# A hybrid decoder layer on eight cores: attention units of eight heads, and another place for scores, normalization and transposes

## The chip, the cores and the metric

The kernel runs on the 8 cores of one Trainium2 chip. Each core takes one prompt of 2048 tokens and 16 of the 128 decoding sequences with 8 new tokens each (2176 tokens), does the whole layer for them, and exchanges nothing with the others. The metric is the device time in microseconds of the slowest core. TensorE multiplies matrices into PSUM (8 banks of 512 float32 columns), VectorE and ScalarE work on the results, GpSimd and SyncE issue the DMA transfers.

## What is computed

```python
proj = x @ w_in                      # gb, gc, h, z_c, q, k, v, z_a, gate_c, gate_a
u = gc * h                           # gated convolution of width 3
y_c = silu(z_c) * gb * (w0*u[t-2] + w1*u[t-1] + w2*u[t])
s = q k^T / 8 - slope * delta        # window of 128 keys; 16 query heads, 4 key heads
m = max(max(s), sink)
p = exp(s - m) / (sum(exp(s - m)) + exp(sink - m))
y_a = silu(z_a) * (p v)
merged = sigmoid(gate_c) * (y_c @ w_conv_out) + sigmoid(gate_a) * (y_a @ w_attn_out)
y = layer_norm(alpha * x + merged @ w_out)
```

The key and value windows and the convolution state are outputs too. Of the ten projections, four belong to the convolution (gc, h, gb, z_c), in that order parts 0 to 3 below.

## The kernel before

Activations lie transposed, features on partitions and tokens along the free dimension, in bf16. The tokens are cut into five ranges of 512, 512, 512, 384 and 256 (`CUTS`, numbered 0 to 4; the last holds prompt tile 15 and the 128 decoding tokens), in 17 tiles of 128. `work_order` writes one list of work items by hand, and every engine walks through it in that order, doing its share of each item and waiting on semaphores for the others; so the list is the order of each queue.

The stages: keys, queries and values (`k`, `q`, `v`); then the convolution stage, 8 blocks (`c`, the channel blocks) by 5 ranges by 4 parts, each part being 16 matmuls of the range's width (item `("c", c, n, part)`, line 442); the attention gate (`z`, 8 blocks by 5 ranges); the merge (`d`, line 453 and 461); the output product with the layer norm (`e`, `la`, `lb`, `last`, line 481).

The convolution's items are: `cg` (ScalarE copies part 0), `cu` (VectorE multiplies it with part 1 into `ubuf`, L676), `ce` (ScalarE takes tanh of part 3, VectorE does three taps L688, L694, L700, the products with parts 3 and 2, L691 and L697, and the result into `YC`, L704). Part p writes bank p, and may start when the last reader of that bank is done.

All attention is woven into this stage. A unit is a tile, a pair of key heads `j` and two of the four query heads of each, so four heads and 68 units (`UNITS`); tile 0 has half the keys, tile 16 is the decoding tokens with their caches. A unit g passes through:

- `s`: four score matmuls (L375) into banks 4 and 5, two at a time on the halves of the array (64x128); VectorE adds the distances and finds the negated maximum, a row of 256 at a time (L640, four per unit); ScalarE takes four exponentials with their sums (L512);
- `n`: VectorE's reciprocal (L650) and four normalizations to bf16 (L655);
- `pt`: eight transposes on TensorE (L402) into bank 6, copied out by ScalarE (L522);
- `pv`: four value matmuls (L415, 128x64) into bank 7, copied into `QA` by ScalarE (L528).

Behind parts 0 and 2 come `n` of unit g-1, `pv` of unit g-3 and `s` of unit g; behind parts 1 and 3 comes `pt` of unit g-2 (in range 4 one unit only). Two buffers of scores, of transposed probabilities and of `ubuf` alternate.

Weights come through a ring of 8 slots (`RING`), one transfer of 128 x 2048 elements per 16-matmul weight block, issued by GpSimd when the item that last used the slot is done (`ring_load`, L781). The caches `ckt` and `cv` are loaded just before the ninth ring load. SyncE copies the old caches into the outputs `ks` and `vs` after eight units (`a_pv, 8`).

## Time and profile before

| | us |
|---|---|
| median of 3 runs (lowest to highest) | 1828.3 (1828.17 to 1882.04) |
| the profiled execution, whole | 1828.7 |
| its span, slowest core | 1827.2 |
| spans of the eight cores | 1825.8 to 1827.2 |
| TensorE busy | 1796.1 (98%) |
| VectorE busy | 717.5 (39%) |
| ScalarE busy | 457.2 (25%) |
| granted TensorE clock, mean of a core | 0.998 |

The span runs from a core's first to its last instruction. Busy times are sums over instructions, in which the modelled end of a pipelined matmul is counted once. In the rows, a time in brackets is idle time of the engine before the first instruction of the row, with the engine and line that ended it; PE is TensorE, PEld its weight loads, DVE VectorE, ACT ScalarE, POOL GpSimd, SP SyncE.

### The profile page before, as it was taken

How to read it: one execution, taken by the hardware profiler on the slowest of the kernel's cores; microseconds unless marked ns; L12 is line 12 of the kernel's file. 1: busy time of each engine (PE TensorE's matmuls, PEld its weight loads, DVE VectorE, ACT ScalarE, POOL GpSimd, SP SyncE). 2: the span in 40 equal slices, each digit the busy share in tenths (PEclk: the TensorE clock that was granted, in tenths of full speed). 3: DMA queues.
4: the chain of work that ended last, by engine and by line, in shares of the span. 5: the costliest groups of instructions: out<-in, count | busy, mean ns of one | idle time of the engine just before them, and what ended most of it. 6: DMA issues, size and time to landing. Idle time of an engine off the chain costs nothing.

```text
span 1827.2 us, 29485 instructions; the slowest of 8 cores (1825.8 to 1827.2 us)
## 1 busy us (share of the span) xinstructions
PE 1796.1 (98%) x10384; PEld 944.2 (52%) x10384; DVE 717.5 (39%) x1854; ACT 457.2 (25%) x1124; POOL 164.3 (9%) x191
## 2 busy tenths in 40 slices
PE   5999999999999999999999999999999999999997
PEld 2465654554554555555444444456655555544443
DVE  0000376766766666444222121222222222246766
ACT  0111244554555554111111111111111111004321
POOL 3000000000000000000000000000000000004432
PEclk9999999999999999999999999999999999999999
DMA  9940525302302202322245444446444444476733
GB/s 145 169 78 1 90 40 110 48 17 32 48 8 41 47 1 48 55 41 35 50 83 84 73 70 75 83 75 105 72 66 69 70 70 70 100 166 204 222 127 115
DMA packets 41276, 141.76 MB, mean 78 GB/s; under 512 B 5872, under 2 KB 9456, under 8 KB 38128
## 3 DMA queue, kind: packets, MB, share of 16 engines
q0 software_dynamic: 27440, 97.36, 33.1%
q1 hardware_dynamic: 13696, 42.51, 7.9%
q8 instruction: 90, 1.47, 0.3%
q14 instruction: 50, 0.41, 0.1%
HBM read 218.72 MB, written 22.42 MB: 132 GB/s over the span
## 4 chain that ended last, share of the span: by engine, by line
PE 98%; DMA 1%; DVE 0%; issue 0%; POOL 0%; DVEq 0%; ACT 0%; ACTq 0%; POOLq 0%
PE ps L442 26%; PE ps L453 26%; PE ps L348 14%; PE ps L461 13%; PE ps L481 13%; PE ps L358 2%; PE ps L402 2%; DMA RING<-w 1%; PE ps L415 1%; PE ps L375 1%; PE ps L320 1%; POOL XT L785 0%; DVE RING L757 0%; PE ps L390 0%; PE ps L384 0%
## 5 line engine op out<-in xcount | busy, mean ns | idle before, releaser
L442 PE MATMUL ps<-XT,RING 128*128 128x512 bf16 (+2 forms) x2560 | 494.2, 347 | 0.0
L453 PE MATMUL ps<-XT,RING 128*128 128x512 bf16 (+2 forms) x2560 | 483.7, 347 | 0.0
L453 PEld LDWEIGHTS ps<-XT,RING 128*128 128x128 bf16 x2560 | 250.5, 98 | 220.1
L442 PEld LDWEIGHTS ps<-XT,RING 128*128 128x128 bf16 x2560 | 241.8, 98 | 207.5 <-issue 13.2
L720 DVE SCALAR_TENSOR_TENSOR SCR<-SCR,ps 128x512 f32<-128x512 f32 (+2 forms) x80 | 48.6, 608 | 481.4 <-PE ps L461 481.4
L781 POOL DMA_DIRECT2D RING<-w x140 | 74.5, 539 | 1256.9 <-PE ps L442 533.9
L348 PE MATMUL ps<-XT,RING 128*128 128x512 bf16 (+2 forms) x768 | 147.6, 355 | 20.4 <-DMA RING<-w 13.8
L512 ACT ACTIVATE SCR<-SCR,nm 128x257 f32<-128x257 f32 (+1 forms) x272 | 133.9, 494 | 93.6 <-DVE nm L640 86.9
L570 ACT ACTIVATE SCR<-ps 128x512 f32<-128x512 f32 (+2 forms) x80 | 42.7, 534 | 426.1 <-PE ps L453 426.1
L640 DVE CUSTOM_DVE_ANT_0 SCR<-ps,negd,nsnk 128x256 f32<-128x256 f32 (+1 forms) x256 | 106.6, 472 | 61.9 <-PE ps L375 56.9
L461 PE MATMUL ps<-QA,RING 128*128 128x512 bf16 (+2 forms) x640 | 130.7, 347 | 0.0
L461 PE MATMUL ps<-YC,RING 128*128 128x512 bf16 (+2 forms) x640 | 130.7, 347 | 0.0
L348 PEld LDWEIGHTS ps<-XT,RING 128*128 128x128 bf16 x768 | 75.8, 99 | 91.2 <-issue 29.8
L348 PE MATMUL ps<-XT,YC 128*128 128x512 bf16 (+2 forms) x608 | 111.6, 345 | 0.0
L461 PEld LDWEIGHTS ps<-QA,RING 128*128 128x128 bf16 x640 | 62.6, 98 | 55.0
L461 PEld LDWEIGHTS ps<-YC,RING 128*128 128x128 bf16 x640 | 62.6, 98 | 55.0
L572 ACT ACTIVATE SCR<-ps 128x512 f32<-128x512 f32 (+2 forms) x80 | 42.7, 533 | 192.6 <-PE ps L453 192.6
L830 POOL TENSOR_TENSOR RING<-RING,SCR 128x2048 f32<-128x2048 f32 x16 | 72.5, 4530 | 149.5 <-DVE RING L752 149.5
L348 PEld LDWEIGHTS ps<-XT,YC 128*128 128x128 bf16 x608 | 59.5, 98 | 50.9
L612 DVE TENSOR_SCALAR QA<-ps,qscale_sb 128x512 bf16<-128x512 f32 (+2 forms) x20 | 13.4, 671 | 180.8 <-PE ps L348 164.3
L655 DVE TENSOR_SCALAR SCR<-SCR,rden 128x256 bf16<-128x256 f32 (+1 forms) x272 | 76.7, 345 | 12.0 <-DVE rden L650 11.8
L724 DVE SCALAR_TENSOR_TENSOR SCR<-SCR,ps 128x512 f32<-128x512 f32 (+2 forms) x80 | 48.6, 608 | 69.4 <-PE ps L461 69.4
(125 smaller groups left out, 1373.9 us busy)
## 6 DMA issues: line engine op xcount, KB each, us to landing
RING<-w POOLq DMA_DIRECT2D x140, 512.0 KB, 6.5
y<-RING SPq DMA_DIRECT2D x16, 1024.0 KB, 4.9
XT<-x SPq DMA_DIRECT2D x18, 512.0 KB, 5.7
XT<-xt POOLq DMA_DIRECT2D x8, 512.0 KB, 24.5
YC<-w POOLq DMA_DIRECT2D x8, 512.0 KB, 44.4
YC<-x SPq DMA_DIRECT2D x16, 256.0 KB, 6.5
QA<-x SPq DMA_DIRECT2D x16, 256.0 KB, 6.6
XT<-wo POOLq DMA_DIRECT2D x2, 2048.0 KB, 31.3
```

The costliest lines, as they stand in the source:

```text
L348: ins = e.matmul(bank(b)[:, 0:w], lhsT=wv[:, kc, :], rhs=xv[:, kc, :], start=kc == 0, stop=kc == 15)
L442: ins = e.matmul(bank(b)[:, 0:w], lhsT=slot(i)[:, kc, :], rhs=xcut(n)[:, kc, :], start=kc == 0, stop=kc == 15)
L453: ins = e.matmul(bank(b)[:, 0:w], lhsT=slot(i)[:, kc, :], rhs=xcut(n)[:, kc, :], start=kc == 0, stop=kc == 15)
L461: ins = e.matmul(bank(b)[:, 0:w], lhsT=slot(i)[:, 8 * (part - 2) + kc, :], rhs=src[:, kc, o:o + w], start=kc == 0, stop=kc == 7)
L481: ins = e.matmul(bank(b), lhsT=merged(n, kc)[:, off:off + 128], rhs=rhs, start=kc == 0, stop=kc == 15)
L512: e.activation(out=tbuf[k][:, i, lo:257], in_=tbuf[k][:, i, lo:257], func=AF.Exp, scale=-1.0, bias=nm[:, k, i:i + 1], accum_out=den[:, k, ...
L640: e.tensor_tensor_reduce(out=tbuf[k][:, i, lo:256], in0=S, in1=negd[:, lo:256], scale=-SLOPES[head(j, half, 2 * h_ + ri)], scalar=sk[:, i: ...
L655: e.tensor_scalar(out=Pn[:, i, lo:256], in0=tbuf[k][:, i, lo:256], scalar1=rden[:, k, i:i + 1], scalar2=None, op0=ALU.mult).then_inc(v_n, 1)
L720: e.scalar_tensor_tensor(out=dga[k][:, 0:w], in0=dga[k][:, 0:w], scalar=1.0, in1=bank((XB[it] + 2) % 8)[:, 0:w], op0=ALU.add, op1=ALU.mult ...
L724: e.scalar_tensor_tensor(out=dga[k + 1][:, 0:w], in0=dga[k + 1][:, 0:w], scalar=1.0, in1=bank((XB[it] + 3) % 8)[:, 0:w], op0=ALU.add, op1= ...
L781: e.dma_start(out=RING[:, i % NRING, :], in_=src_ap).then_inc(d_w[i % NRING], 16)
L830: e.tensor_tensor(out=yt[t % 2], in0=yt[t % 2], in1=bvec, op=ALU.add).then_inc(g_lb, 1)
```

## The change

A unit becomes a tile and a pair `j` of key heads with all eight query heads: 34 units. The score matmuls of a unit are eight, into banks 3 to 6; its transposes are sixteen, in two groups of eight, each released by four normalized rows and written over banks 3 and 4 after the scores in all four have been read; its values are eight matmuls into one bank. There is one buffer of scores, of probabilities and of transposed probabilities, each twice as large. In the list, `pt` of the last unit stands behind part 0 of the next range (behind part 1 in range 4 from block 2 on, and then not again in range 0 of the next block), `pv` of the last unit and `s` of the new one behind `cu` of part 1, `n` behind part 2; from block 2 on range 4 takes no new unit. The order of tiles is another: tile 16 comes in block 1, tile 0 in range 4 of blocks 0 and 1.

The convolution's parts take turns in banks 0 to 2. The taps and the product with part 2 become an item `ct` behind part 2; `ce` keeps the product with part 3 and the result. `ubuf` is single. Ring loads 8 to 39 are split in four transfers each and wait for a number of finished parts; the caches come in eight pieces with the first of them, into other columns of `YC`. The copies to `ks` and `vs` don't wait for units. `d_id` is split into one semaphore for the identity and one (`d_tab`) for the tables.

```diff
-UNITS = [(0, j, rp) for j in range(2) for rp in range(2)] + [(16, j, sp) for j in range(2) for sp in range(2)] + \
-        [(t, j, rp) for t in range(1, 16) for j in range(2) for rp in range(2)]
+UNITS = [(1, 0), (1, 1), (2, 0), (2, 1), (0, 0), (16, 0), (16, 1), (3, 0), (3, 1), (0, 1)] + [(t, j) for t in range(4, 16) for j in range(2)]
...
+                if (part == 1 if n == 4 and c >= 2 else part == 0) and unit(g - 1) and (n > 0 or c <= 2):
+                    w += [("pt", unit(g - 1))]
                 if part == 1:
                     w += [("cu", c, n)]
+                    if n < 4 or c < 2:
+                        w += [("pv", unit(g - 1))] if unit(g - 1) else []
+                        w += [("s", unit(g))] if unit(g) else []
+                        g += 1
+                if part == 2:
+                    w += [("ct", c, n)]
+                    if n < 4 or c < 2:
+                        w += [("n", unit(g - 1))] if unit(g - 1) else []
                 if part == 3:
                     w += [("ce", c, n)]
-
-                if part in (0, 2) and (n < 4 or part == 0):
-                    w += [("n", unit(g - 1))] if unit(g - 1) else []
-                    w += [("pv", unit(g - 3))] if unit(g - 3) else []
-                    w += [("s", unit(g))] if unit(g) else []
-                    g += 1
-                if part in (1, 3) and (n < 4 or part == 3):
-                    w += [("pt", unit(g - 2))] if unit(g - 2) else []
-    assert g - 3 >= nu
+    w += [("pv", unit(g - 1))]
+    assert g == nu
...
-        tbuf = [SCR[:, 0:1040].rearrange("p (i s) -> p i s", i=4), SCR[:, 1040:2080].rearrange("p (i s) -> p i s", i=4)]
-        Pn = SCR[:, 2080:2592].bitcast(BF16).rearrange("p (i s) -> p i s", i=4)
-        PTs = [SCR[:, 2592 + 512 * i:3104 + 512 * i].bitcast(BF16).rearrange("p (a b s) -> p a b s", a=2, b=2) for i in range(2)]
-        ubuf2 = [SCR[:, 3616 + 514 * i:4130 + 514 * i] for i in range(2)]
-        ubuf = [b_[:, 2:514] for b_ in ubuf2]
+        tbuf = SCR[:, 0:2080].rearrange("p (i s) -> p i s", i=8)
+        P = SCR[:, 2080:3104].bitcast(BF16).rearrange("p (i s) -> p i s", i=8)
+
+        PT = SCR[:, 3104:4128].bitcast(BF16).rearrange("p (c a b s) -> p c a b s", c=2, a=2, b=2)
+
+        ubuf2 = SCR[:, 4128:4642]
+        ubuf = ubuf2[:, 2:514]
...
+        QUARTERED = range(8, 40)
+
         def ring_ready(e, i):
-            e.wait_ge(d_w[i % NRING], 16 * (i // NRING + 1))
+            e.wait_ge(d_w[i % NRING], 16 * sum(4 if k in QUARTERED else 1 for k in range(i % NRING, i + 1, NRING)))
...
-        BS, BPT, BPV = (4, 5), 6, 7
+        BS, BPV = (3, 4, 5, 6), 7
+
+        CB = {it: (ORD[it] - 1) % 3 for it in WORK if it[0] == "c"}
...
+                    take(BS[0], (v_t, 8 * o_))
+                    for b in BS[1:]:
+                        take(b)
...
+                        for rp in range(2):
+                            for ri in range(2):
+                                for half in range(2):
+                                    hs = slice(half * 64, half * 64 + 64)
+                                    ins = e.matmul(bank(BS[2 * rp + half])[:, ri * 256 + unit_lo(u):ri * 256 + 256],
+                                                   lhsT=qT[hs, 4 * j + 2 * rp + ri, t * 128:(t + 1) * 128],
+                                                   rhs=kT[hs, j, k0:(t + 1) * 128], start=True, stop=True)
...
+                    e.wait_ge(v_t, 8 * ORD[("s", u)])
+                    for rp in range(2):
+                        b = take(BS[rp], (a_pt, 2 * (o_ - 1) + rp + 1))
+                        e.wait_ge(v_n, 8 * (o_ - 1) + 4 * (rp + 1))
+                        for half in range(2):
+                            for blk in range(1 if u[0] == 0 else 0, 2):
+                                for ri in range(2):
+                                    c0 = ((half * 2 + blk) * 2 + ri) * 128
+                                    ins = e.transpose(bankb(b)[:, c0:c0 + 128], P[:, 4 * rp + half * 2 + ri, blk * 128:(blk + 1) * 128], identb[:])
+                        ins.then_inc(p_pt, 1)
...
+                    e.wait_ge(a_pt, 2 * o_)
                     e.wait_ge(a_v, ORD[("v", t)])
-                    if t < 16:
-                        for blk in range(1 if t == 0 else 0, 2):
+                    for rp in range(2):
+                        Pt = PT[:, rp]
+                        c_ = 256 * rp
+                        if t < 16:
+                            for blk in range(1 if t == 0 else 0, 2):
+                                for half in range(2):
+                                    g = 2 * j + half
+                                    ins = e.matmul(bank(b)[half * 64:half * 64 + 64, c_:c_ + 256], lhsT=vT[:, t - 1 + blk, g * 64:(g + 1) * 64],
+                                                   rhs=Pt[:, half, blk, :], start=blk == 0 or t == 0, stop=blk == 1, tile_position=(0, half * 64))
...
-                    b = take(part, [(a_cg, ce), (v_cu, ORD[("cu", c, n)]), (v_s2, ce), (v_s1, ce)][part])
-                    if part == 1 and n == 4:
-                        free[b] = [(v_cu, ORD[("cu", c, n)])]
+                    b = take(CB[it], [(a_cg, ce), (v_cu, ORD[("cu", c, n)]), (v_s2, ce), (v_s1, ce)][part])
...
+                    if o_ > 1:
+                        e.wait_ge(v_n, 8 * (o_ - 1))
+                    for i in range(8):
+                        e.wait_ge(v_t, 8 * (o_ - 1) + i + 1)
+                        e.activation(out=tbuf[:, i, lo:257], in_=tbuf[:, i, lo:257], func=AF.Exp, scale=-1.0, bias=nm[:, i:i + 1],
+                                     accum_out=den[:, i:i + 1]).then_inc(a_e, 1)
                 elif kind == "pt":
-                    u = it[1]
-                    P = PTs[UN[u] % 2]
-                    e.wait_ge(p_pt, o_)
-                    if o_ > 2:
-                        e.wait_ge(p_pv, o_ - 2)
-                    src = bankb(BPT).rearrange("p (a b s) -> p a b s", a=2, b=2)
-                    b0 = 1 if u[0] == 0 else 0
-                    e.activation(out=P[:, :, b0:2, :], in_=src[:, :, b0:2, :], func=AF.Copy, bias=0.0, scale=1.0).then_inc(a_pt, 1)
+                    b0 = 1 if it[1][0] == 0 else 0
+                    if o_ > 1:
+                        e.wait_ge(p_pv, o_ - 1)
+                    for rp in range(2):
+                        e.wait_ge(p_pt, 2 * (o_ - 1) + rp + 1)
+                        src = bankb(BS[rp]).rearrange("p (a b s) -> p a b s", a=2, b=2)
+                        e.activation(out=PT[:, rp, :, b0:2, :], in_=src[:, :, b0:2, :], func=AF.Copy, bias=0.0, scale=1.0).then_inc(a_pt, 1)
...
+                    e.wait_ge(a_e, 8 * o_)
+                    e.reciprocal(out=rden[:, :], in_=den[:, :]).then_inc(v_rd, 1)
                     e.wait_ge(v_rd, o_)
                     if o_ > 1:
-                        e.wait_ge(p_pt, o_ - 1)
-                    for i in range(4):
-                        e.tensor_scalar(out=Pn[:, i, lo:256], in0=tbuf[k][:, i, lo:256], scalar1=rden[:, k, i:i + 1], scalar2=None,
+                        e.wait_ge(p_pt, 2 * (o_ - 1))
+                    for i in range(8):
+                        e.tensor_scalar(out=P[:, i, lo:256], in0=tbuf[:, i, lo:256], scalar1=rden[:, i:i + 1], scalar2=None,
...
+                elif kind == "ct":
+
                     c, n = it[1:]
-                    o, w = CUTS[n]
+                    w = CUTS[n][1]
                     wp = w if n < 4 else 128
...
+                    e.wait_ge(v_cu, o_)
+                    e.wait_ge(v_cc, o_)
...
+                    e.wait_ge(p_c, ORD[("c", c, n, 2)])
+                    e.tensor_tensor(out=t1b[:, 0:w], in0=t1b[:, 0:w], in1=bank(CB[("c", c, n, 2)])[:, 0:w], op=ALU.mult).then_inc(v_s2, 1)
+                elif kind == "ce":
+                    c, n = it[1:]
+                    o, w = CUTS[n]
+                    e.wait_ge(a_cz, o_)
+                    e.scalar_tensor_tensor(out=szb[0][:, 0:w], in0=szb[0][:, 0:w], scalar=1.0, in1=bank(CB[("c", c, n, 3)])[:, 0:w], op0=ALU.add,
+                                           op1=ALU.mult).then_inc(v_s1, 1)
+                    e.wait_ge(v_s1, o_)
...
-            e.dma_start(out=YC[:, 8704:12800], in_=ckt_d[:, :]).then_inc(d_cache, 16)
-            e.dma_start(out=vc, in_=cv_d.rearrange("b s e -> s b e")).then_inc(d_cache, 16)
-            for i in range(8, R_WO + 4):
+            for q in range(32 * 4):
+                i, quarter = 8 + q // 4, q % 4
+                if quarter == 0:
+                    _, s, val = RINGLOADS[i - NRING]
+                    e.wait_ge(s, val)
+
+                if q > 0:
+                    e.wait_ge(p_c, 20 * (q // 16) + (q % 16) * 20 // 16)
+                if q < 8:
+                    if q < 4:
+                        e.dma_start(out=YC[:, 4352 + 1024 * q:5376 + 1024 * q], in_=ckt_d[:, 1024 * q:1024 * q + 1024]).then_inc(d_cache, 16)
+                    else:
+                        e.dma_start(out=vc[:, 4 * q - 16:4 * q - 12, :], in_=cv_d[4 * q - 16:4 * q - 12].rearrange("b s e -> s b e")).then_inc(d_cache, 16)
+                e.dma_start(out=RING[:, i % NRING, quarter * 512:(quarter + 1) * 512],
+                            in_=w_d[RINGLOADS[i][0]][:, quarter * 512:(quarter + 1) * 512]).then_inc(d_w[i % NRING], 16)
+            for i in range(40, R_WO + 4):
...
-            e.wait_ge(a_pv, 8)
```

## Rows read from the trace of the kernel before

**Rows 1.** the page's chain that ended last: its share of the span by line
```profile
PE ps L442 26%; PE ps L453 26%; PE ps L348 14%; PE ps L461 13%; PE ps L481 13%; PE ps L358 2%; PE ps L402 2%; DMA RING<-w 1%; PE ps L415 1%; PE ps L375 1%; PE ps L320 1%; POOL XT L785 0%; DVE RING L757 0%; PE ps L390 0%; PE ps L384 0%
```

**Rows 2.** a stage: us; busy PE, PEld, DVE, ACT, POOL; PEclk, DMA share, rate
```profile
206.30:758.00 551.70, 550.37 (x3726) 292.08 (x3725) 363.28 (x1306) 269.14 (x776) 17.73 (x34) 1.00 0.27 44
```

**Rows 3.** TensorE's waits: total us, times, longest
```profile
PE ps L348 <- DVE SCR L691: 1.2, 1, 1.2
```

**Rows 4.** the chain from 571 to 580 us: start, us, what
```profile
570.93 3.56 PE ps L442 x16
574.49 0.45 PE ps L402 x8
574.94 3.45 PE ps L442 x16
578.39 0.34 PE ps L415 x4
578.73 0.32 PE ps L375 x4
```

**Rows 5.** TensorE in order of time, tile 0: start, us, what
```profile
228.20 0.30 PE L415 MATMUL ps<-SCR,KV 128*64 128x256 bf16 x2
228.43 0.28 PE L375 MATMUL ps<-KV,QA 64*128 64x128 bf16 x4
228.65 3.63 PE L442 MATMUL ps<-XT,RING 128*128 128x512 bf16 x16
```

**Rows 6.** TensorE in order of time, ranges 3 and 4 of block 5
```profile
608.92 2.77 PE L442 MATMUL ps<-XT,RING 128*128 128x384 bf16 x16
...
613.82 0.41 PE L415 MATMUL ps<-SCR,KV 128*64 128x256 bf16 x4
614.16 0.39 PE L375 MATMUL ps<-KV,QA 64*128 64x256 bf16 x4
614.49 5.41 PE L442 MATMUL ps<-XT,RING 128*128 128x256 bf16 x48
```

**Rows 7.** instructions by line and form: the value matmuls; busy us, mean ns
```profile
L415 PE MATMUL ps<-SCR,KV 128*64 128x256 bf16 x248 | 25.8, 285 | 0.0
```

**Rows 8.** VectorE in order of time, a range of 512
```profile
574.60 0.69 DVE L676 TENSOR_TENSOR SCR<-SCR,ps 128x512 f32<-128x512 f32 x1 [0.48 <-PE ps L442]
575.21 0.17 DVE L650 RECIPROCAL rden<-den 128x4 f32<-128x4 f32 x1
575.55 1.14 DVE L655 TENSOR_SCALAR SCR<-SCR,rden 128x256 bf16<-128x256 f32 x4 [0.18 <-DVE rden L650]
576.61 0.17 DVE L633 COPY SCR<-nsnk 128x4 f32<-128x4 f32 x1
579.28 0.48 DVE L640 CUSTOM_DVE_ANT_0 SCR<-ps,negd,nsnk 128x256 f32<-128x256 f32 x1 [2.50 <-PE ps L375]
...
580.90 0.48 DVE L688 TENSOR_SCALAR SCR<-SCR,cwt 128x512 f32<-128x512 f32 x1
```

**Rows 9.** VectorE's taps, a range of 512 and one of 384
```profile
569.09 0.75 DVE L700 SCALAR_TENSOR_TENSOR SCR<-SCR,cwt 128x512 f32<-128x512 f32 x1
570.02 0.69 DVE L704 SCALAR_TENSOR_TENSOR YC<-SCR 128x512 bf16<-128x512 f32 x1 [0.18 <-DVE SCR L700]
...
613.95 0.61 DVE L700 SCALAR_TENSOR_TENSOR SCR<-SCR,cwt 128x384 f32<-128x384 f32 x1
```

**Rows 10.** ScalarE in order of time: copy of transposes, one exponential
```profile
567.01 1.02 ACT L522 ACTIVATE SCR<-ps 128x1024 bf16<-128x1024 bf16 x1
...
573.43 0.50 ACT L512 ACTIVATE SCR<-SCR,nm 128x257 f32<-128x257 f32 x1
```

**Rows 11.** DMA issues from 180 to 420 us: KB each, median us to landing
```profile
RING<-w POOLq DMA_DIRECT2D x16, 512.0 KB, 9.5
```

**Rows 12.** TensorE after a pause: at the start, at the gate blocks
```profile
26.60 6.22 PE L348 MATMUL ps<-XT,RING 128*128 128x512 bf16 x16 [1.48 <-DMA RING<-w]
...
758.03 6.20 PE L348 MATMUL ps<-XT,RING 128*128 128x512 bf16 x28 [1.21 <-DVE SCR L691]
```

More of the change, by code:

```diff
@@ L131, in build_nc @@
     ORD = ordinals(WORK)
+    UN = {u: i for i, u in enumerate(UNITS)}
     with ExitStack() as es:
@@ L277, in build_nc @@
                 QV[it] = (k_, q_cnt[k_])
-        UN = {u: i for i, u in enumerate(UNITS)}
         XB, r_ = {}, 0
@@ L394, in prog_pe @@
                     u = it[1]
-                    b = take(BPT, (a_pt, o_))
-                    e.wait_ge(d_id, 48)
-                    e.wait_ge(v_n, 4 * ORD[("n", u)])
-                    for half in range(2):
-                        for blk in range(1 if u[0] == 0 else 0, 2):
-                            for ri in range(2):
-                                c0 = ((half * 2 + blk) * 2 + ri) * 128
-                                ins = e.transpose(bankb(b)[:, c0:c0 + 128], Pn[:, half * 2 + ri, blk * 128:(blk + 1) * 128], identb[:])
@@ new lines, in prog_pe @@
+                                hs = slice(half * 64, half * 64 + 64)
+                                e.matmul(bank(b)[hs, c_:c_ + 256], lhsT=vT[:, 16, g * 64:(g + 1) * 64], rhs=Pt[:, half, 1, :], start=True, stop=False,
+                                         tile_position=(0, half * 64))
+                            for si in range(2):
+                                for sl in range(4):
+                                    for half in range(2):
+                                        g = 2 * j + half
+                                        hs = slice(half * 64, half * 64 + 64)
+                                        c0 = c_ + si * 128 + sl * 32
+                                        ins = e.matmul(bank(b)[hs, c0:c0 + 32], lhsT=vc[:, 4 * (2 * rp + si) + sl, g * 64:(g + 1) * 64],
+                                                       rhs=Pt[:, half, 0, si * 128 + sl * 32:si * 128 + sl * 32 + 32], start=False, stop=si == 1 and sl == 3,
+                                                       tile_position=(0, half * 64))
@@ L541, in prog_act @@
                         e.wait_ge(d_vo, 32)
-                    e.activation(out=gcs[:, 0:w], in_=bank(0)[:, 0:w], func=AF.Copy, bias=0.0, scale=1.0).then_inc(a_cg, 1)
+                    e.activation(out=gcs[:, 0:w], in_=bank(CB[("c", c, n, 0)])[:, 0:w], func=AF.Copy, bias=0.0, scale=1.0).then_inc(a_cg, 1)
                 elif kind == "ce":
@@ L621, in prog_dve @@
                     u = it[1]
-                    t, j, h_ = u
-                    k, lo = UN[u] % 2, unit_lo(u)
+                    t, j = u
+                    lo = unit_lo(u)
                     if o_ == 1:
@@ L628, in prog_dve @@
                         e.wait_ge(v_neg, 2)
[L629 to L633 removed]
+                        e.wait_ge(d_tab, 32)
+                    if o_ > 1:
+                        e.wait_ge(v_n, 8 * (o_ - 1))
@@ L634, in prog_dve @@
+                    sk = (nsnk if t < 16 else nsnks)[:, 8 * j:8 * j + 8]
+                    e.tensor_copy(out=tbuf[:, :, 256:257], in_=sk.rearrange("p (i o) -> p i o", o=1)).then_inc(v_sk, 1)
                     e.wait_ge(p_s, o_)
                     e.wait_ge(v_sk, o_)
-                    for i in range(4):
-                        half, ri = i // 2, i % 2
-                        S = bank(BS[half])[:, ri * 256 + lo:ri * 256 + 256]
+                    for i in range(8):
+                        rp, half, ri = i // 4, i // 2 % 2, i % 2
+                        S = bank(BS[2 * rp + half])[:, ri * 256 + lo:ri * 256 + 256]
@@ L659, in prog_dve @@
                     w = CUTS[n][1]
-                    u, up = ubuf[o_ % 2], ubuf[(o_ - 1) % 2]
+                    hb = bank(CB[("c", c, n, 1)])
                     wp = w if n < 4 else 128
@@ L689, in prog_dve @@
                     ins.then_inc(v_t1, 1)
-                    e.wait_ge(a_cz, o_)
-                    e.scalar_tensor_tensor(out=szb[0][:, 0:w], in0=szb[0][:, 0:w], scalar=1.0, in1=bank(3)[:, 0:w], op0=ALU.add, op1=ALU.mult).then_inc(v_s1, 1)
                     e.wait_ge(v_t1, o_)
@@ L695, in prog_dve @@
                     ins.then_inc(v_t2, 1)
-                    e.wait_ge(v_s1, o_)
-                    e.tensor_tensor(out=szb[0][:, 0:w], in0=szb[0][:, 0:w], in1=bank(2)[:, 0:w], op=ALU.mult).then_inc(v_s2, 1)
                     e.wait_ge(v_t2, o_)
@@ L959 @@
     rr = (np.arange(128) // 8) % 4
-    snks = np.stack([sk[4 * (2 * j + half) + rr] for j in range(2) for half in range(2) for si in range(2)], axis=1)
+    snks = np.stack([sk[4 * (2 * j + half) + rr] for j in range(2) for sp in range(2) for half in range(2) for si in range(2)], axis=1)
     lng = np.ascontiguousarray(np.broadcast_to(np.asarray(ln_g, f32)[0][None, :], (128, D)))
```

139 lines of the change are left out of this document (49 added, 90 removed).

## The prediction, made before the change was run

> **What bounds the kernel now.** Start with the page's chain of work that ended last: its first seven entries are all TensorE matmuls, led by the gated-convolution and gate products [rows 1]. So only what lengthens or shortens TensorE's own sequence counts. The table of windows by stage then says where the change can act: the convolution stage, with all attention units in it, fills 206.3 to 758.0 us, TensorE is busy for 550.37 of its 551.70 us, VectorE for 363.28 (66%), ScalarE for 269.14 (49%), and the granted clock is 1.00 [rows 2]. TensorE does not wait for anybody inside it; the one wait is 1.2 us at its end [rows 3]. There is no stall to win back. What can be won is TensorE time that does no useful streaming, and the chain in the middle of the stage shows it [rows 4]: a projection part of 16 matmuls takes 3.45 us after transposes, but 3.56 after attention scores. A unit of four heads costs 0.34 (values), 0.32 (scores), 0.11 (that lengthening) and 0.45 (transposes), 1.22 us in all.
>
> **What of that is fixed.** Compare units of different size. Two value matmuls (one pair, the two halves of the array side by side) last 228.43 - 228.20 = 0.23 us [rows 5], four last 0.34 [rows 4]: a further pair costs 0.11 and the place itself 0.12. Four score matmuls of 128 columns take 228.65 - 228.43 = 0.22 [rows 5], of 256 columns 0.32 [rows 4], so streaming a pair of 256 costs about 0.11 here too and 0.10 is fixed. The change of shape between 128x128, 128x64 and 64x128 is paid on entering a place, not by the work in it. Transposes cost nothing fixed: eight take 0.45, 56 ns each.
>
> **The change, part by part.**
> *Units of eight heads, 34 for 68.* Every matmul, softmax row and transpose stays. A merged pair of value-and-score places costs, instead of 2 x (0.34 + 0.32 + 0.11) = 1.54 us, one place with two pairs more of each. If a pair costs 0.11: 1.54 falls to 0.77 + 0.44 = 1.21, saving 0.33. It can be dearer: the four value matmuls span 0.41 us and one of them takes 0.285 on average [rows 6, 7], so the second pair starts about 0.13 after the first; the score places span 0.02 less, so about 0.12: 0.77 + 0.26 + 0.24 = 1.27, saving 0.27. I take 0.28, since it is the step between pairs that repeats. 34 x 0.28 = 9.5 us saved, bounds 9.2 and 11.2.
>
> *Scores moved behind part 1, taps and normalization behind part 2, transposes behind part 0 of the next range.* This makes a serial chain on VectorE that must end before TensorE reaches the transposes. Set zero at the end of part 1. TensorE: values 0.34 + 0.24, scores 0.32 + 0.24, so the scores end at 1.14. VectorE starts its score rows 0.22 later (578.73 + 0.32 = 579.05 in the chain [rows 4], 579.28 on VectorE [rows 8]), that is 1.36. The product `cu` and the sink copy fit ahead of it: `cu` starts 0.11 after the end of part 1 and the two take 0.61 and 0.16 (574.60 to 575.21, and the copy's own 0.17 [rows 8]). Eight rows at 0.405 (579.28 to 580.90 for four [rows 8]) end at 4.6. The taps of a 512 range: the first 0.48 + 0.18 [rows 8], then two dependent ones of 0.93 each (569.09 to 570.02, 0.18 of it the wait for its own predecessor) [rows 9] and the product with part 2 at 0.6, as `cu`: 3.12; end 7.72. ScalarE's eight exponentials at 0.495 (0.50 a row, a little overlapped) run behind the rows and end near 6 [rows 10]. Reciprocal plus wait 0.34, eight normalizations at 0.265 (575.55 to 576.61 for four [rows 8]): the first four done at 9.1, all at 10.2.
> TensorE reaches the first transposes at 1.14 + 0.11 + 3 x 3.45 = 11.6 and the second eight at 12.05. Slack 1.8 us; no wait. Four other cases, with parts of 2.61 (384) and 1.75 us (256), the rows' 2.77 and 5.41 less the last matmul's tail of 0.16 [rows 6]:
> range 2 (last part 384): transposes at 10.8 and 11.2, slack 1.0, eight times;
> range 3 with taps of 384 (2.65 instead of 3.12: a dependent tap costs 0.61 + 0.18 = 0.79 for 0.93 [rows 9], and the first and the product 0.60 and 0.47), all normalized at 9.8. In blocks 2 to 7 the transposes come behind part 1 of range 4: 1.25 + 2 x 2.61 + 2 x 1.75 = 9.95 and 10.4, slack 0.6, six times;
> range 3 in blocks 0 and 1, transposes already behind part 0: 8.2 and 8.65. The first four rows are ready at 8.7 and the last at 9.8, plus a release of about 0.1 to 0.2: **1.35 us of stall, twice, 2.7 us**;
> range 4 in blocks 0 and 1 has tile 0, whose rows are 128 wide: transposes at 8.0, rows ready by about 8.1. Nothing.
> Bounds for these stalls: 0 (the chain a little shorter than my sum) and 6 (0.2 us late in the six tight cases as well, and 2.4 each in the two).
>
> *Three banks for the projections, four for scores, transposes into the scores' first two.* A part needs the bank of the part before the last two, 7 us or more ago; the latest release, the part 2 bank behind the taps, comes at 7.7 and is wanted at 12.5. The transposes' two copies (about 1 us each [rows 10]) end near 14.2, the values come at 16. Each has over 1 us cover; without it the loss would be the difference. One gain: the gate blocks start today on the bank of the last part 3 and wait 1.2 us for it [rows 3]. The first gate block keeps its bank number 3, which is now a scores bank and long free: 1.2 us saved.
>
> *Weights in quarters, paced.* 128 transfers for 32 on GpSimd's queue, each behind a wait on finished parts, with the eight cache pieces in front of the first eight. Nothing else is in that queue. Each block's 16 quarters are released over the 20 parts of the block before. The last goes out with five parts to run, 2 x 1.75 + 3 x 3.45 + 2.1 of attention = 16 us; landing takes above zero and below the 9.5 us of a whole load [rows 11]. Zero. The cache pieces are out by the eighth part and wanted 20 parts in. The two copies of the old cache, now not held back by `a_pv` on SyncE's queue, start some 95 us earlier, when only the cache and ring loads share the engines: zero. Issuing more costs GpSimd only.
>
> **Sum.** 1827.2 (this execution's span) - 9.5 - 1.2 + 2.7 = 1819.2. The page's execution took 1828.7 in all and the median of the runs is 1828.3, 1.1 above the span: **1820.3 us**, 0.4% less. A measurement here tells about 2% from no change; this is a fifth of that.
>
> **Rivals.**
> A. *VectorE's chain is longer than summed* (more release waits between dependent operations, slower rows beside ScalarE's exponentials). With x us more per unit the stalls grow by 2x + 6(x - 0.6) + 8(x - 1.0) and, above 1.8, 16(x - 1.8). The gain of 8 us is gone at x = 1.2; x = 2 gives 4 + 8.4 + 8 + 3.2 = 24, 1844 us; over 2% slower needs x near 2.7. For it: 11 of 15.5 us of a range are VectorE's, and it waits in order. Against: each figure is a measured start to the next. This is the case that ends slower than before. 9%.
> B. *The shape change is paid inside a unit too*, between its two halves: then no saving, 1828.3 - 1.2 + 2.7 = 1829.8. Against: a place with four matmuls is only 0.11 dearer than one with two. 6%.
> C. *The pauses lower TensorE's clock.* After idle at the start, 16 matmuls took 6.22 us where 16 later take 3.6, so a fall costs 2.6 us; but after the pause of 1.21 us behind dense work, 28 matmuls ran in 6.20, 0.216 each, the 2.4 GHz level [rows 12]. Two pauses of 1.35 are alike; if both fell, 1825.5; if all 34 units paused and fell, 1820 + 88 = 1908. 1%.
> The Trainium skill, page "TensorE: Matmul & The Clock Gate", section "A second HAM failure mode: psum-queue depth-cycling", speaks against fewer banks: small idles between matmul groups that cycle through banks make the clock swing between its levels. By that rule C happens at every unit; the pause in the trace does not agree.
> D. *Weights late*: a quarter that takes over 16 us. If the last of each of eight loads were 5 us late, 1820 + 40 = 1860. Against: 9.5 for the whole. 1%.
> The Trainium skill, "DMA: Bandwidth & Descriptors", section "Bandwidth", asks for transfers of 1 MiB or more and calls those under 64 KB descriptor-bound; the quarters read 256 KB, so by it they move at a lower rate, which only matters if D's margin is used up.
>
> **Numbers.** The forecast holds 80% with its own range 1817 to 1823 (saving 9.2 to 11.2, stalls 0 to 6). Something better than it (no stall, cheaper pairs): 3% more at 1814 to 1817. A, B, C, D 17%; most of A lies under 1829 (x below 1.3). Range **1816 to 1827**: left out are about 14 in 100. Faster by over 2% (under 1792): nothing in the stage can give it, 1%. Slower by over 2% (over 1865): parts of A and C, 2%. Within: 97%.
>
> **What would show it.** Same counts of transposes, value and score matmuls; in the chain, value places of about 0.6 and score places of 0.55 us, the part behind them still 3.56; the stage shorter by 7 to 9 us and no other stage by more than 1.2. In TensorE's waits a line on the normalization (VectorE) of two to three us with few entries; if it has 8 or more, A. No wait on weights, and none at the first gate block. Value places of 0.8 us or more would show B.

## The result, and the profile after

| | before | after |
|---|---|---|
| median, us | 1828.3 | 1818.4 (1818.2 to 1819.1, 5 runs) |
| profiled execution, whole | 1828.7 | 1818.2 |
| span, slowest core | 1827.2 | 1816.7 |
| TensorE busy | 1796.1 | 1785.5 |
| convolution stage | 555.5 | 545.7 |

The ratio is 0.9946, with a 95% interval of 0.9930 to 0.9962: 9.9 us less, where 8.0 was forecast. In some executions the cores of one die show a lower granted clock and the time is longer (three of the five of before: 1882.0, 2028.2 and 2195.3 us); all medians and ratios of this document are taken from the others.

The page of the kernel after, its first line, the busy times, and the chain that ended last, against [rows 1]:

```profile
span 1816.7 us, 29178 instructions; the slowest of 8 cores (1816.2 to 1816.7 us)
...
PE 1785.5 (98%) x10384; PEld 951.7 (52%) x10384; DVE 715.7 (39%) x1786; ACT 449.9 (25%) x1090; POOL 219.8 (12%) x293
...
PE ps L469 26%; PE ps L458 25%; PE ps L358 14%; PE ps L477 13%; PE ps L497 13%; PE ps L368 2%; PE ps L417 2%; DMA RING<-w 1%; PE ps L432 1%; PE ps L387 1%; PE ps L330 1%; DVE SCR L652 0%; DVE SCR L666 0%; POOL XT L804 0%; DVE RING L776 0%
```

TensorE has the same 10384 matmuls and is busy 10.6 us less: the gain is time inside TensorE's sequence. VectorE has 68 instructions fewer (half of the reciprocals and sink copies), which saves nothing, as it sets no end.

The table of windows, after, from the first matmul of the convolution stage to the first of the gate (columns as in [rows 2]):

```profile
201.19:746.89 545.70, 543.33 (x3746) 301.17 (x3744) 364.23 (x1246) 261.68 (x741) 75.73 (x139) 1.00 0.31 40
```

Between the same two matmuls the kernel before takes 202.51 to 758.03, 555.52 us ([rows 2] begins within the first part). So 9.82 of the 10.5 us of span lie in this stage, at the same granted clock of 1.00, and all eight cores show the same two lengths of it, within 0.03 us. The other 0.7 us: on the two cores profiled here the stage begins 1.3 us earlier, where the waits for the first transfers were shorter, and 0.6 is given back behind it. That start varies from core to core as much (200.9 to 202.5 us before, 200.4 to 201.6 after).

TensorE's waits, after (us in total, times, longest), against [rows 3]:

```profile
...
PE ps L417 <- DVE SCR L666: 2.1, 4, 0.7
```

Above it in the list stand only the transfers of the kernel's start, below it one idle time of 0.2 us that waits for nothing. The wait at the first gate block is gone, and the transposes (L417) wait four times for the normalization (L666).

TensorE in order of time, after: the place of those waits, and the start of the gate:

```profile
262.49 0.61 PE L417 MATMUL ps<-identb,SCR 128*128 128x128 bf16 x8 [0.60 <-DVE SCR L666]
263.54 0.61 PE L417 MATMUL ps<-identb,SCR 128*128 128x128 bf16 x8 [0.44 <-DVE SCR L666]
263.99 1.91 PE L458 MATMUL ps<-XT,RING 128*128 128x256 bf16 x16
265.82 0.63 PE L432 MATMUL ps<-SCR,KV 128*64 128x256 bf16 x8
...
746.33 0.63 PE L432 MATMUL ps<-SCR,KV 128*64 128x256 bf16 x8
746.89 19.41 PE L358 MATMUL ps<-XT,RING 128*128 128x512 bf16 x101
```

This is behind range 3 of block 0, the first place that the prediction named; the other is block 1. The rows also show how to price a wait: the two groups of eight start 263.54 - 262.49 = 1.05 us apart, where unhindered ones are 0.45 apart [rows 4], so 0.60 is lost where the row lists 0.44. The modelled end of a row lies 0.16 us past the point where the next matmul could start, so **each listed wait for another engine costs its length and 0.16**. By that the four waits cost 2.1 + 4 x 0.16 = 2.7 us, and the one of before at the gate 1.2 + 0.16 = 1.4.

The chain in the middle of the stage, after, against [rows 4]:

```profile
563.20 0.89 PE ps L417 x16
564.09 3.45 PE ps L458 x16
567.54 0.56 PE ps L432 x8
568.10 0.54 PE ps L387 x8
568.64 10.47 PE ps L458 x48
579.11 0.89 PE ps L417 x16
```

Values take 0.56 for 2 x 0.34, scores 0.54 for 2 x 0.32, and the three parts behind them 10.47, which is 3 x 3.45 and 0.12 once. A merged place thus costs 0.56 + 0.54 + 0.11 = 1.21 us in place of 1.54: 0.33 saved. Single matmuls of this place in the trace show where the time goes: the four pairs of values start 0.13, 0.11 and 0.11 us apart, so only the first step is longer. Sixteen transposes take 0.89, as two times eight did.

VectorE in order of time, the same unit, after, against [rows 8, 9]:

```profile
567.72 0.69 DVE L690 TENSOR_TENSOR SCR<-SCR,ps 128x512 f32<-128x512 f32 x1 [4.42 <-PE ps L458]
...
574.49 0.69 DVE L714 TENSOR_TENSOR SCR<-SCR,ps 128x512 f32<-128x512 f32 x1 [0.17 <-DVE SCR L710]
575.10 0.20 DVE L661 RECIPROCAL rden<-den 128x8 f32<-128x8 f32 x1
575.47 2.19 DVE L666 TENSOR_SCALAR SCR<-SCR,rden 128x256 bf16<-128x256 f32 x8 [0.18 <-DVE rden L661]
577.58 0.68 DVE L719 SCALAR_TENSOR_TENSOR SCR<-SCR,ps 128x512 f32<-128x512 f32 x1
```

Counted from the end of part 1 (567.54) the normalization ends at 10.0 (the next operation starts then) and the transposes start at 11.6; the prediction had 10.2 and 11.6.

DMA issues from 200 to 420 us, after (KB each, median us to landing), against [rows 11]:

```profile
RING<-w POOLq DMA_DIRECT2D x51, 128.0 KB, 3.5
YC<-ckt POOLq DMA_DIRECT2D x4, 256.0 KB, 16.8
```

A quarter lands in 3.5 us, a whole load in 9.5; TensorE waits for neither.

**The account of the stage:** 34 places x 0.33 = 11.2 saved, 1.4 saved at the gate, 2.7 paid in the new waits: 9.9, and 9.8 is measured.

### The profile page after: what moved, and what is told of

The parts are those of the page before. It is cut to its first block, busy times and chain, and to the rows that moved or that the text cites. A ratio compares the mean times of both kernels' runs of the same rounds, so it can differ in the third digit from the quotient of the medians.

```text
span 1816.7 us, 29178 instructions; the slowest of 8 cores (1816.2 to 1816.7 us)
## 1 busy us (share of the span) xinstructions
PE 1785.5 (98%) x10384; PEld 951.7 (52%) x10384; DVE 715.7 (39%) x1786; ACT 449.9 (25%) x1090; POOL 219.8 (12%) x293
## 4 chain that ended last, share of the span: by engine, by line
PE 97%; DMA 1%; DVE 1%; issue 0%; POOL 0%; DVEq 0%; POOLq 0%
PE ps L469 26%; PE ps L458 25%; PE ps L358 14%; PE ps L477 13%; PE ps L497 13%; PE ps L368 2%; PE ps L417 2%; DMA RING<-w 1%; PE ps L432 1%; PE ps L387 1%; PE ps L330 1%; DVE SCR L652 0%; DVE SCR L666 0%; POOL XT L804 0%; DVE RING L776 0%
## 5 line engine op out<-in xcount | busy, mean ns | idle before, releaser
L469 PE MATMUL ps<-XT,RING 128*128 128x512 bf16 (+2 forms) x2560 | 483.7, 347 | 0.0
L458 PE MATMUL ps<-XT,RING 128*128 128x512 bf16 (+2 forms) x2560 | 482.2, 347 | 0.0
L739 DVE SCALAR_TENSOR_TENSOR SCR<-SCR,ps 128x512 f32<-128x512 f32 (+2 forms) x80 | 48.6, 608 | 481.7 <-PE ps L477 481.7
L358 PE MATMUL ps<-XT,RING 128*128 128x512 bf16 (+2 forms) x768 | 147.9, 355 | 17.5 <-DMA RING<-w 13.5
L800 POOL DMA_DIRECT2D RING<-w x108 | 57.5, 540 | 723.4 <-PE ps L469 544.4
L846 POOL DMA_DIRECT2D RING<-w x128 | 68.9, 538 | 445.0 <-PE ps L458 424.4
L652 DVE CUSTOM_DVE_ANT_0 SCR<-ps,negd,nsnk 128x256 f32<-128x256 f32 (+1 forms) x256 | 104.0, 473 | 11.2 <-PE ps L387 10.8
L666 DVE TENSOR_SCALAR SCR<-SCR,rden 128x256 bf16<-128x256 f32 (+1 forms) x272 | 73.7, 345 | 6.3 <-DVE rden L661 6.2
```

What stands on the lines that cost most here:

```text
L358: ins = e.matmul(bank(b)[:, 0:w], lhsT=wv[:, kc, :], rhs=xv[:, kc, :], start=kc == 0, stop=kc == 15)
L458: ins = e.matmul(bank(b)[:, 0:w], lhsT=slot(i)[:, kc, :], rhs=xcut(n)[:, kc, :], start=kc == 0, stop=kc == 15)
L469: ins = e.matmul(bank(b)[:, 0:w], lhsT=slot(i)[:, kc, :], rhs=xcut(n)[:, kc, :], start=kc == 0, stop=kc == 15)
L652: e.tensor_tensor_reduce(out=tbuf[:, i, lo:256], in0=S, in1=negd[:, lo:256], scale=-SLOPES[head(j, half, 2 * rp + ri)], scalar=sk[:, i:i + ...
L666: e.tensor_scalar(out=P[:, i, lo:256], in0=tbuf[:, i, lo:256], scalar1=rden[:, i:i + 1], scalar2=None, op0=ALU.mult).then_inc(v_n, 1)
L739: e.scalar_tensor_tensor(out=dga[k][:, 0:w], in0=dga[k][:, 0:w], scalar=1.0, in1=bank((XB[it] + 2) % 8)[:, 0:w], op0=ALU.add, op1=ALU.mult ...
```

## The experiments

Each time is a median; ratios are against the kernel before, run beside it (1828.3 to 1828.5 us), with their 95% intervals. "Stage" is again the time from the first convolution matmul to the first of the gate: 555.5 before, 545.7 after. The theory: TensorE loses about 0.1 us each time that consecutive matmuls change their tile shape. A place (values, then scores, between two projection parts) has three such changes: 128x128 to 128x64, to 64x128, and back to 128x128. Transposes are 128x128 and have none. Half the places do away with half the changes, and that is the gain. The rivals: the gain comes from the other arrangement of VectorE's work, from the paced loads, or from fewer waits.

### Two places of four matmuls again, all else as after

```diff
                     for kc in range(16):
+                        if kc == 4 and part == 2:
+                            rest()
```

Shown is the call alone: `rest` issues the second four value and score matmuls, which are taken out of the first place. VectorE no longer waits for all eight scores: it starts its first four rows after the first four.

> The new kernel, with each unit's values and scores in two places instead of one: the first half behind part 1, the second half behind the fourth matmul of part 2. All matmuls, rows and transposes stay, only the number of places goes back from 34 to about 68. Theory (the saving is the fixed cost of a place, 0.12 + 0.10 + 0.11 us): convolution stage longer by 34 x 0.33 = 11.2 us, less up to 1.5 us because VectorE starts its first four rows 0.5 us earlier and the waits for normalized rows shrink; so +9.5 to +11.5 us on the kernel. Rival (the gain comes from the order of the items, from the bank plan or from paced loads, not from the number of places): within 1.5 us of the new kernel.

1828.2 us, ratio 0.9999 (0.9989 to 1.0008); stage 555.4, 9.7 more than after. Its chain, and its wait:

```profile
574.84 0.34 PE ps L349 x4
575.18 0.33 PE ps L322 x4
575.51 0.97 PE ps L480 x4
576.48 0.34 PE ps L349 x4
576.82 0.32 PE ps L322 x4
```

```profile
PE ps L458 <- DVE SCR L690: 0.9, 2, 0.4
```

The whole gain goes with the one edit, though order, banks, buffers and loads are those of after. The account: 34 x 0.33 = 11.2 more for the places, and waits of 0.9 + 2 x 0.16 = 1.2 in place of 2.7: 9.7, as measured.

### At one spot, but values, scores, values, scores

The only difference to the kernel of the run above:

```diff
-                        if kc == 4 and part == 2:
+                        if kc == 0 and part == 2:
```

> The new kernel, with the four groups of a place in the order values, scores, values, scores at one and the same spot between parts 1 and 2. Theory (each change of the array's shape costs about 0.1 us, wherever it stands): two more changes, 34 x 0.22 = 7.5 us longer, less up to 1.5 for the earlier start of VectorE: +6 to +7.5 us. Rival (what costs is only leaving and re-entering the projection matmuls): within 1.5 us of the new kernel. A per-unit cost of the half itself would show here and in the run with split places alike.

1824.7 us, 0.9980 (0.9971 to 0.9989); stage 552.0, 6.3 more than after. Its chain:

```profile
573.00 0.34 PE ps L349 x4
573.34 0.32 PE ps L322 x4
573.66 0.34 PE ps L349 x4
574.00 0.32 PE ps L322 x4
```

It has the waits of the run above, 1.5 us less than after, so the two added changes of shape cost (6.3 + 1.5) / 34 = 0.23 us a unit, 0.115 each. The split place of the run above adds three changes a unit and costs 0.33: 0.11 each. So it is the number of changes that is paid, wherever they stand. The Trainium skill says in "TensorEngine Tiling (Array Packing)", section "Key Properties", that a change of tiling mode drains the TensorE; the 0.11 us a change agrees.

### Whole loads in place of the paced quarters

```diff
-        QUARTERED = range(8, 40)
+        QUARTERED = range(0)
...
+            e.dma_start(out=YC[:, 4352:8448], in_=ckt_d[:, :]).then_inc(d_cache, 16)
+            e.dma_start(out=vc, in_=cv_d.rearrange("b s e -> s b e")).then_inc(d_cache, 16)
+            for i in range(8, R_WO + 4):
```

The loop over quarters goes, with its waits on finished parts; the caches come in two pieces.

> The new kernel with the ring loads and the cache loads of the kernel before: whole transfers, issued when the slot is free, caches in two pieces. Theory (the pacing changes nothing on TensorE's path): within 1 us, same waits of TensorE in the stage. Rival (the quarters remove contention or delay weights): slower or faster by more than 2 us, with TensorE waits on a transfer in one of the two.

1818.4 us, 0.9945 (0.9929 to 0.9960); stage 545.7, the same waits. The pacing gives and costs nothing.

### The gate's bank, in the kernel before

```diff
+            if it == ("z", 0, 0):
+                r_ += 1
```

> The kernel before, with the gate blocks starting on bank 4 instead of bank 3, and nothing else. Theory (1.2 of the gain is this wait): TensorE's wait of 1.2 us on VectorE at the first gate block is gone, -1.2 us. Rival (the next wait takes its place, since VectorE still has the last range to finish): a wait on another bank, 0 us.

1826.8 us, 0.9992 (0.9982 to 1.0002): by the interval no difference is certain, but the stage is 554.1, 1.4 shorter, and the wait of [rows 3] is not in its list. TensorE in order of time:

```profile
749.77 6.71 PE L444 MATMUL ps<-XT,RING 128*128 128x256 bf16 x60
756.32 5.99 PE L350 MATMUL ps<-XT,RING 128*128 128x512 bf16 x27
```

This also shows the 0.16: the modelled end is 749.77 + 6.71 = 756.48, the next matmul starts at 756.32.

### Normalization ahead of the taps where TensorE waits

```diff
+                    early = n == 3 and c < 2
+                    w += [("n", unit(g - 1))] if early else []
                     w += [("ct", c, n)]
-                    if n < 4 or c < 2:
+                    if (n < 4 or c < 2) and not early:
```

> The new kernel with the normalization ahead of the taps in range 3 of blocks 0 and 1, the two places where TensorE waits 1.1 us each for normalized rows. Theory (that chain on VectorE is late there by 1.1 us, and the taps in front take 2.5): both waits vanish, -2.1 us, stage 543.5 us, no new wait at the bank of part 2. Rival (the wait moves: the exponentials on ScalarE or the part 2 bank become late): waits of the same sum under another name, 0 us.

A miss: 1823.0 us, 0.9970 (0.9957 to 0.9983), 4.6 us slower than after; stage on the slowest core 550.9, 5.2 more. Its waits, TensorE in order of time, and its windows (columns as in [rows 2]):

```profile
PE ps L460 <- DVE SCR L716: 3.8, 2, 1.9
PE ps L419 <- DVE SCR L668: 0.3, 2, 0.2
```

```profile
263.02 0.61 PE L419 MATMUL ps<-identb,SCR 128*128 128x128 bf16 x8 [0.17 <-DVE SCR L668]
265.54 3.10 PE L460 MATMUL ps<-XT,RING 128*128 128x256 bf16 x16 [1.91 <-DVE SCR L716]
268.57 1.05 PE L434 MATMUL ps<-SCR,KV 128*64 128x256 bf16 x8
```

```profile
264.00:266.00 2.00, 0.46 (x5) 0.44 (x6) 1.64 (x3) 0.88 (x1) 0.00 (x0) 1.00 0.74 73
266.00:268.00 2.00, 2.00 (x12) 1.43 (x10) 0.64 (x2) 0.00 (x0) 0.00 (x0) 0.52 0.17 25
268.00:270.00 2.00, 2.00 (x21) 1.03 (x19) 0.66 (x4) 0.27 (x1) 0.53 (x1) 0.63 0.04 8
270.00:272.00 2.00, 2.00 (x20) 1.79 (x19) 1.83 (x13) 1.70 (x8) 0.00 (x0) 1.00 0.50 65
```

Two things that had not been weighed. The taps' last product (L716) is what frees the bank of part 2, and with three banks in turn part 1 of the next range wants that bank right behind the transposes: what was taken from the transposes' wait is paid there, with more. And on this core, behind the pause of 1.9 us that both places have, the granted clock falls to the 1.2 GHz level for about 3.5 us: the part takes 3.10 for 1.91 and the values 1.05 for 0.63, together 1.6. The account: waits of 4.1 + 4 x 0.16 = 4.7 for 2.7, and two falls of 1.6: 5.2, as measured.

The slowest core is not the typical one. All eight have both pauses, but the clock fell twice on three of them, once on one and never on four. Core 3, of the same execution:

```profile
265.81 1.91 PE L460 MATMUL ps<-XT,RING 128*128 128x256 bf16 x16 [1.91 <-DVE SCR L716]
```

The stage takes 547.7 us on the cores without a fall, 549.3 on the one with one and 550.9 to 551.0 on those with two: 2.0 us for the longer waits, and 1.6 for each fall.

### More work on VectorE: how near is rival A?

```diff
+                    if n < 4 or c < 2:
+                        for _ in range(2):
+                            extra += 1
+                            e.tensor_scalar(out=t1b[:, 0:512], in0=TABS[:, 0:512], scalar1=1.0, scalar2=None, op0=ALU.mult).then_inc(v_x, 1)
+                            e.wait_ge(v_x, extra)
```

The second kernel has `range(4)`. The added operations stand ahead of the taps; their result is overwritten.

> The new kernel with two extra VectorE operations of 512 columns in front of each unit's taps (their result is overwritten), about 1.3 us per unit. It measures the slack of VectorE's chain. Theory (slack 1.5 in ranges 0 and 1, about 0.8 in range 2, 0.5 in range 3, none in range 3 of blocks 0 and 1): waits grow by 2 x 1.3 + 6 x 0.8 + 8 x 0.5 = 11 us, so the whole gain of the change is used up. Rival (the chain is hidden more deeply, by the wait on the exponentials or because it overlaps): under 4 us.

> The same with four extra operations, about 2.6 us per unit. Theory: 2 x 2.6 + 6 x 2.1 + 8 x 1.8 + 16 x 1.1 = 50 us more waiting than the new kernel, so slower than the kernel before by about 2%; the waits stand on the normalized rows, and where they push the bank of part 2 too, somewhat more. Rival (deeper slack): under 20 us. If the pauses lowered the granted clock, more than 34 x 2.6 us on top of that.

With two 1832.9 us, 1.0026 (1.0016 to 1.0036), stage 560.1; with four 1864.9 us, 1.0202 (1.0186 to 1.0218), stage 591.5. VectorE in order of time shows that the unit grew by less than intended: with two, and with four, the first tap starts 1.06 and 2.13 us after the added work has begun; with two, in range 3 of block 0:

```profile
259.38 0.95 DVE L705 TENSOR_SCALAR SCR<-TABS 128x512 f32<-128x512 bf16 x2
260.44 0.42 DVE L708 TENSOR_SCALAR SCR<-SCR,cwt 128x384 f32<-128x384 f32 x1
```

TensorE's waits, with two and with four:

```profile
PE ps L417 <- DVE SCR L667: 7.8, 19, 2.0
...
PE ps L458 <- DVE SCR L720: 2.3, 6, 0.6
```

```profile
PE ps L417 <- DVE SCR L667: 26.7, 43, 2.8
...
PE ps L458 <- DVE SCR L720: 8.5, 6, 1.7
```

With two: 10.1 + 25 x 0.16 = 14.1 of waits, less the 2.7 of after, and one fall of the clock, 1.6: 13.0 of the 14.4 us by which the stage grew. The other 1.4 has no row in the list, but the trace shows it: five times the transposes start 0.2 to 0.3 us late, too little for a listed wait. With four: 35.2 + 49 x 0.16 = 43.0, less 2.7, and two falls: 43.5 of 45.8. At 1.06 us rival A's formula gives 2.1 + 2.8 + 0.5 = 5.4 us, and the waits alone grew by 11.4: the break-even lies below 1.1 us, not at 1.2, and the slope is steeper. The two expectations, 11 and 50 us more waiting, had taken 1.3 and 2.6 us of work for what was 1.06 and 2.13. The formula had left out the six waits for the bank of part 2 (L720), and that a late normalization costs a second wait for its second half.

### The decoding tile's scores grouped by shape

Tile 16's two units each alternate four times between 64x128 and 64x32 score matmuls. Here all of the first shape come before all of the second: six changes fewer a unit.

```diff
+                        for sq in range(4):
+                            sp, si = sq // 2, sq % 2
                             for sl in range(4):
```

> The new kernel with tile 16's score matmuls of 64x128 ahead of those of 64x32, and nothing else. Theory (a change of shape costs about 0.1 us each, as two extra ones per unit cost 6.3 us in 34 units): the two places of tile 16 fall from 1.36 to about 0.7 us, -1.3 us against the new kernel, 1817.0. Rival (the gain between the two earlier runs was only the clock, which fell once instead of twice): 1818.4.

1816.9 us, 0.9937 (0.9924 to 0.9950); stage 544.3, 1.4 less than after, for 12 x 0.11 = 1.3. In the trace the scores of the first of the two units take 0.67 us instead of 1.36. The price of a change, read in two places, forecasts a third.

### Grouped, and normalization first

The two edits shown above together.

> The new kernel with the normalization first in range 3 of blocks 0 and 1, and in tile 16 the eight score matmuls of 64x128 ahead of the 32 of 64x32, instead of changing the shape at every group of sequences. Theory (a change of shape costs about 0.1 us): 6 changes fewer in each of two units, -1.2 us, with the 2.1 of the waits -3.3 us against the new kernel. Rival (changes between row tilings cost nothing): -2.1 us only.

A miss: 1820.6 us, 0.9959 (0.9945 to 0.9972), 2.2 us slower than after where 3.3 less was expected; stage 547.9, 3.6 more than grouped alone. TensorE in order of time, both places:

```profile
265.77 2.93 PE L462 MATMUL ps<-XT,RING 128*128 128x256 bf16 x16 [1.91 <-DVE SCR L718]
...
339.38 1.91 PE L462 MATMUL ps<-XT,RING 128*128 128x256 bf16 x16 [1.92 <-DVE SCR L718]
```

The same pause, and only the first is followed by a slow part. Waits of 4.7 for 2.7 and one fall of 1.6 make 3.6. Of the eight cores here six had one fall and two none (stage 546.3 to 546.4).

### Grouped, and scores ahead of values

```diff
-                        w += [("pv", unit(g - 1))] if unit(g - 1) else []
                         w += [("s", unit(g))] if unit(g) else []
+                        w += [("pv", unit(g - 1))] if unit(g - 1) else []
```

> As the run with grouped shapes, and in every place the scores before the values. Theory: TensorE's time is the same (three changes of shape either way), but VectorE's rows start about 0.4 us earlier, so of the 2.1 us of waits for normalized rows about 0.8 go: 1816.2. Rival (VectorE starts no earlier, because the product with part 1 holds it, or ScalarE's copy of the values behind the exponentials delays a bank): 1817.0 or more.

1816.0 us, 0.9932 (0.9919 to 0.9945): the lowest median of all, 2.4 us under the changed kernel; its interval and that of after overlap, so the order of the two rests on the stages (543.4 and 545.7) as much as on the ratios. Its wait:

```profile
PE ps L419 <- DVE SCR L668: 1.4, 4, 0.4
```

The scores now end 0.56 us earlier, but VectorE first does the product with part 1 and the sink copy, so that in range 3 its rows start only 0.36 earlier (1.39 us after the place begins, then 1.03). Each of the two stalls shrinks by about that, in all from 2.7 to 1.4 + 4 x 0.16 = 2.0; the stage is 0.9 shorter than grouped alone.

### Grouped, with range 4 of blocks 0 and 1 a part later

```diff
-                if (part == 1 if n == 4 and c >= 2 else part == 0) and
+                if (part == 1 if n == 4 else part == 0) and
```

The unit's values and scores in those two ranges move one part later too.

> As the run with grouped shapes, and in range 4 of blocks 0 and 1 everything one part later: transposes behind part 1, values and scores behind part 2, normalization behind these. Theory (the normalized rows of range 3 are ready by then, the copies of the transposes just about): waits 2.1 to about 0.8, 1815.8 to 1816.2. Rival (the wait moves to the copies on ScalarE in front of the values, or to the rows of tile 0 at the next block): 1817 or more, with the wait under that name.

A miss: 1817.4 us, 0.9941 (0.9928 to 0.9954); stage 545.1, 0.8 more than grouped alone. Its waits:

```profile
PE ps L423 <- DVE SCR L672: 1.9, 4, 0.5
PE ps L438 <- ACT SCR L542: 0.4, 1, 0.4
```

The stall is not won but moved to the next transposes, and values wait for ScalarE's copy once.

### All three

> Grouped shapes, scores before values and range 4 of blocks 0 and 1 one part later. Theory: nearly all waits of the stage go, about 1815.3, 3 us below the new kernel. Rival: a wait of a microsecond or two elsewhere takes back what the move gave, as in the run with the normalization first, and a pause near 2 us also lowers the granted clock.

A miss: 1816.5 us, 0.9935 (0.9921 to 0.9949); stage 543.7, 0.3 more than without the later range 4. The waits on the normalization fall to 0.7 in 2, and one of 0.6 of the scores on ScalarE's copy takes their place; no pause was long, and the clock did not fall.

## Why the prediction was right, and where not

- **What bounds the kernel: right.** The gain is in TensorE's own sequence; the loads (whole or in quarters) and VectorE's count of instructions moved nothing.
- **Units of eight heads: the mechanism right, the size off, and this is the step that missed.** The prediction had both prices for a further pair on the table, 0.11 and about 0.13, and took 0.28 a place "since it is the step between pairs that repeats". It does not repeat. The 0.41 of [rows 6] spans one step only, the first of a place, behind the change of shape; eight matmuls take 0.56, so the two further pairs cost 0.22, 0.11 each. The 0.33 that the prediction had worked out and set aside is the measured one: 11.2 for 9.5, 1.7 of the 2.5 us by which the span was missed. The length of a place in the chain [rows 4, 5] was the better row than the modelled length of a group.
- **Rival B fell**: value places of 0.56, not over 0.8, and undoing the merging alone brought the 9.7 us back.
- **The two stalls: right in place, number and size**, 2.7 for 2.7, and right in the prediction of none anywhere else. In the list they read as 2.1.
- **The gate's bank: right in kind, 1.2 taken for 1.4**, since the list leaves out 0.16. Undoing it alone in the kernel before gave the 1.4 with nothing else changed.
- **Three banks for the projections: right for this kernel** (no wait on them), but the cover of "over 1 us" is that of the order as it is. With normalization first, or 1.06 us more on VectorE, part 2's bank came late.
- **Outside the stage**: zero was assumed, the span shows 0.7 less, from an earlier start of the stage, which varies by over 1 us from core to core in each kernel. It is no effect of the change that any run shows. That start moved by 1.3, more than the 1.2 that the prediction allowed any other stage.
- **Weights and caches: right**, zero.
- **Rival A**: did not occur; its price was too low by more than half (5.4 for 11.4 us of waits) and its break-even too far off.
- **Rival C**: its first part held, as pauses of 0.60 and 0.44 us left the clock at 1.00. That the kernel stands near it was not seen: with normalization first, a pause of 1.9 us was followed by a fall in 13 of 32 cases, and one fall cost 1.6 us where the prediction took 2.6 from the kernel's start. By the rule of the Trainium skill that the prediction weighed ("TensorE: Matmul & The Clock Gate", "A second HAM failure mode: psum-queue depth-cycling") small idles between matmul groups would make the clock swing; the trace of the kernel after does not agree, 1.00 throughout the stage.

The sum with the measured terms: 1827.2 - 11.2 - 1.4 + 2.7 = 1817.3, and 1816.7 is measured. The time, 1818.4, lies inside the range of 1816 to 1827 but near its low end, 1.9 under the forecast. The range's upper half came from rival A, which the profile of before could hardly price. The text also held that a measurement tells about 2% from no change; the interval here reaches 0.16% to either side, so the gain of 0.54% is one that is measured.

## What to carry to other kernels

Where TensorE is never idle, count how often consecutive matmuls change their tile shape: each change costs about 0.11 us here in each order that was tried, so gather small odd-shaped work into few places, and within a place by shape. Price a merged group by the start of the next work, not by the modelled length of its rows, and add the modelled tail to every wait in a list. Before an engine's work is put in another order to save a short stall, ask which bank or buffer the delayed piece releases: here, with the normalization first, a longer wait turned up there than the one saved, and at nearly 2 us it cost the clock as well on some of the cores. Read such a fall on all eight cores: the slowest is the slowest because it fell.

## What was not expected of the hardware

- The price of a change of shape is the same in four settings: 0.115 (alternating), 0.11 (split), 0.12 (tile 16, 1.4 us for 12), 0.11 (between places). It is paid on the way into the new shape: the four value matmuls behind a change step 0.13 us once, then 0.11.
- The granted clock after a pause, over all eight cores of the profiled executions. Pauses of up to 0.66 us, a second of 0.45 close behind, never lowered it. Single pauses of 1.3 to 1.65 us, eight on each core with four added VectorE operations, never did. Pauses of 1.9 us (normalization first) did in 13 of 32 cases. With two added operations each core had one of 1.66 and one of 2.01 us, each with 0.44 behind it, and fell exactly once: seven behind the shorter, one behind the longer. Those of 2.73 and 2.85 us did in 15 of 16. A fall lasted some 3.5 us and cost 1.6. So the length of the pause alone does not decide; what does stays open.
- A quarter of 128 KB lands in 3.5 us where the whole took 9.5 in the kernel before and 8.5 in the changed one, with other traffic beside each.
